# Experts' down weights in 8 KB runs through GpSimd's queue, and routing weights as two rounded parts

## What was changed

The down weights of an expert are laid on the partitions in another order: a partition now holds rows 2p and 2p+1, which lie side by side in memory (8 KB), where it held rows p and 128+p (two runs of 4 KB). The hidden values are written in the matching order by ScalarE's Silu and VectorE's product, with a stride of two on the side that is read. GpSimd issues the loads of the down weights, in a program that stands before the last norms of its own; SyncE keeps the gate and up weights. The three columns that `tensor_prepare` multiplies become six, of the rounded type: a rounded part, the rest that rounding left, and the token's number in one of them and again in the other; the product is one of rounded operands, and VectorE adds the two parts of a weight.

```diff
-        self.pair_route = spare[:, 64:64 + NT * 3 * pairs].rearrange("p (t a n) -> p t a n", t=NT, a=3)
+        self.pair_route = rounded("pair_route", self.work_base, 20480, NT, 6, pairs)
...
 def sync_pair(k, sp, n, first):
...
-    if not first:
-        sp.e.wait_ge(S["moe_down"].sem, n.times(2, -2))
-    for own, e in enumerate(experts):
-        sp.e.dma_start(k.down[s][:, 2 * own:2 * own + 2, :], down_v[bass.ds(e, 1)].rearrange("n p k c -> p (n k) c")).then_inc(
-            S[f"expert_down{s}_landed"].sem, 16)
...
 def tensor_prepare(k, e, n, b, pick):
-    for t in range(NT):
-        mm = e.matmul(k.bank[b][:, 0:3], flat(pick, t).bitcast(F32), k.pair_route[:, t, :, bass.ds(n.at, 1)].rearrange("p a n -> p (a n)"),
+    for t in range(NT):
+        mm = e.matmul(k.bank[b][:, 0:6], flat(pick, t), k.pair_route[:, t, :, bass.ds(n.at, 1)].rearrange("p a n -> p (a n)"),
                       start=(t == 0), stop=(t == NT - 1))
...
+def scalar_silu(k, e, h, b):
+    return e.activation(k.exp_hidden[h].rearrange("p (two n) -> p two n", two=2),
+                        k.bank[b][:, 0:k.D_EXP].rearrange("p (n two) -> p two n", two=2), ACT.Silu)
...
-    dve.e.tensor_copy(k.pair_route[:, :, 0:2, :], k.bank[u.b][:, NT * N_EXP:2 * NT * N_EXP].rearrange(
-        "p (t a n) -> p t a n", t=NT, a=2)).then_inc(dve.step(), 1)
+    route = k.bank[u.b][:, NT * N_EXP:2 * NT * N_EXP].rearrange("p (t a n) -> p t a n", t=NT, a=2)
+    dve.e.tensor_copy(k.pair_route[:, :, 0:2, :], route).then_inc(dve.step(), 1)
...
+        for a in (2, 5):
+            dve.e.tensor_scalar(k.pair_route[:, t, a, :], k.number[:, :].to_broadcast([P, N_EXP // 2]), float(P * t), None,
+                                ALU.add).then_inc(dve.step(), 1)
+    dve.own()
+    dve.e.tensor_tensor(k.pair_route[:, :, 3:5, :], route, k.pair_route[:, :, 0:2, :].bitcast(F32), ALU.subtract).then_inc(
+        dve.step(), 1)
...
 def vector_weights(k, e, x, b, room, signal):
     for own, rows in enumerate((slice(0, room), slice(room, P))):
-        e.tensor_copy(k.slot_weight[x][rows, :], k.bank[b][rows, own:own + 1]).then_inc(signal.sem, 1)
+        e.tensor_reduce(k.slot_weight[x][rows, :], k.bank[b][rows, own:own + 4:3], AX_X, ALU.add).then_inc(signal.sem, 1)
...
 def vector_hidden(k, e, h, b):
-    return e.scalar_tensor_tensor(k.exp_hidden[h], k.exp_hidden[h], k.slot_weight[h], k.bank[b][:, k.D_EXP:2 * k.D_EXP],
-                                  ALU.mult, ALU.mult)
+    own = k.exp_hidden[h].rearrange("p (two n) -> p two n", two=2)
+    up = k.bank[b][:, k.D_EXP:2 * k.D_EXP].rearrange("p (n two) -> p two n", two=2)
+    return e.scalar_tensor_tensor(own, own, k.slot_weight[h], up, ALU.mult, ALU.mult)
...
+        if (name, t) == ("post", 0):
+            pool.wait_ge(*k.uses["merged_turn", 3].emptied)
+            gpsimd_down(k, pool, Pair(0), first=True)
+        if (name, t) == ("post2", 0):
+            pool.wait_ge(*k.units["w_out_2", 1].done)
+            gpsimd_down(k, pool, Pair(1), first=True)
+            for number in range(2, k.N_EXP // 2):
+                gpsimd_down(k, pool, Pair(number), first=False)
...
+def gpsimd_down(k, pool, n, first):
+    S, s = k.S, n.slot
+    down_v = k.a["w_expert_down_2"][0].rearrange("e (p k) c -> e p (k c)", p=P)
+    experts = pair_experts(k, pool, n)
+    if not first:
+        pool.e.wait_ge(S["moe_down"].sem, n.times(2, -2))
+        pool.e.wait_ge(S["over_tensor"].sem, n.times(OVER_T, -OVER_T))
+    for own, e in enumerate(experts):
+        pool.e.dma_start(k.down[s][:, 2 * own:2 * own + 2, :].rearrange("p k c -> p (k c)"),
+                         down_v[bass.ds(e, 1)].rearrange("n p c -> p (n c)")).then_inc(
+            S[f"expert_down{s}_landed"].sem, 16)
```

More of the change, by code:

```diff
@@ L666, in sync_experts, with pair_experts @@
         sync_pair(k, sp, Pair(number), first=False)
+def pair_experts(k, engine, n):
+    if n.number < FIXED:
+        return [2 * n.number, 2 * n.number + 1]
+    engine.wait_ge(k.S["order_ready"], 1)
+    return [engine.e.value_load(k.order[0:1, c:c + 1], min_val=0, max_val=k.N_EXP - 1)
+            for c in (n.number, k.N_EXP // 2 + n.number)]
 def sync_pair(k, sp, n, first):
@@ L671, in sync_pair @@
     gu_v = k.a["w_expert_gu_2"][0].rearrange("e (p k) c -> e p (k c)", p=P)
[L672 to L678, removed]
+    experts = pair_experts(k, sp, n)
     if not first:
@@ L1915, in scalar_pair @@
     e.wait_ge(S["moe_gated"].sem, n.times(1, 1))
-    e.activation(k.exp_hidden[s], k.bank[n.banks[0]][:, 0:k.D_EXP], ACT.Silu).then_inc(S["moe_silu"].sem, 1)
+    scalar_silu(k, e, s, n.banks[0]).then_inc(S["moe_silu"].sem, 1)
     load = e.value_load(k.most[0:1, bass.ds(n.at, 1)], min_val=0, max_val=TESTED_MAX)
@@ L1947, in scalar_over @@
     e.wait_ge(T, n.times(OVER_T, x * T_BLOCK + 4))
-    e.activation(k.exp_hidden[2], k.bank[b[0]][:, 0:k.D_EXP], ACT.Silu).then_inc(done, 1)
+    scalar_silu(k, e, 2, b[0]).then_inc(done, 1)
     e.wait_ge(T, n.times(OVER_T, x * T_BLOCK + 5))
@@ L2591, in vector_sorted @@
         dve.step(), 1)
-    dve.e.tensor_copy(k.pair_route[:, :, 0:2, :], k.bank[u.b][:, NT * N_EXP:2 * NT * N_EXP].rearrange(
-        "p (t a n) -> p t a n", t=NT, a=2)).then_inc(dve.step(), 1)
+    route = k.bank[u.b][:, NT * N_EXP:2 * NT * N_EXP].rearrange("p (t a n) -> p t a n", t=NT, a=2)
+    dve.e.tensor_copy(k.pair_route[:, :, 0:2, :], route).then_inc(dve.step(), 1)
     dve.wait_ge(S["number_landed"], 16)
     for t in range(NT):
-        dve.e.tensor_scalar(k.pair_route[:, t, 2, :], k.number[:, :].to_broadcast([P, N_EXP // 2]), float(P * t), None,
-                            ALU.add).then_inc(dve.step(), 1)
+        for a in (2, 5):
[4 more added lines that the diff above has]
+        dve.step(), 1)
     dve.e.tensor_tensor(k.over_row, k.bank[u.b][0:1, (2 * NT + 1) * N_EXP:(2 * NT + 2) * N_EXP], k.room[0:1, :],
```

## What the kernel has to compute

```python
def swiglu_2(h, w_gu, w_down):
    gate, up = jnp.split(h @ w_gu, 2, axis=-1)
    return (jax.nn.silu(gate) * up) @ w_down

def moe_ffn(h, w_router, b_router, w_gu, w_down, w_sh_gu, w_sh_down):
    ...
    _, top_e = lax.top_k(sel, TOP_K)
    w = jnp.take_along_axis(scores, top_e, axis=1)
    w = w / jnp.sum(w, axis=-1, keepdims=True) * ROUTED_SCALE
    ...
    def expert_block(acc, blk):
        tok, wts, e = blk
        out = swiglu_2(h_pad[tok], w_gu[e], w_down[e])
        return acc.at[tok].add(out * wts[:, None].astype(out.dtype)), None
    ...
    return acc[:N] + swiglu_2(h, w_sh_gu, w_sh_down)
```

## Where the time went without the edit

| | before |
|---|---|
| median of 3 executions | 1394.75 us (1392.43 to 1399.56) |
| the profiled execution, its time | 1393.41 us |
| its span in the profile | 1391.7 us |
| TensorE busy | 1306.4 us, 94% |
| VectorE busy | 543.8 us, 39% |
| ScalarE busy | 451.4 us, 32% |
| GpSimd busy | 25.1 us, 2% |
| SyncE's DMA queue | 343.91 MB in 110920 packets |
| HBM traffic over the span | 251 GB/s |

### Profiler output for the unedited kernel

The page is one execution under the profiler, slowest core; times in us unless marked ns, Lnnn a source line. Parts: engine busy times, 40 slices in busy tenths (PEclk is TensorE's granted clock), DMA queues, the critical chain, the costliest instruction groups (busy, mean ns, idle before and its releaser), DMA issues.

```text
span 1391.7 us, 19361 instructions
## 1 busy us (share of the span) xinstructions
PE 1306.4 (94%) x7577; PEld 816.8 (59%) x7578; DVE 543.8 (39%) x943; ACT 451.4 (32%) x732; POOL 25.1 (2%) x60
## 2 busy tenths in 40 slices
PE   6999898899999999899998898999999999999996
PEld 4666576667677787678866545445444444454442
DVE  3425744365443545753556326122222222222222
ACT  3425533354544535464562012011111111111111
POOL 0000000010000000000000000000000000000000
PEclk9999999999999999999999998899999999999998
DMA  9873324255977556456520175399999999999990
GB/s 325 262 250 121 121 97 145 91 176 187 332 258 260 201 181 212 136 197 188 182 91 1 61 289 227 145 363 413 413 411 407 399 413 411 408 413 411 409 409 37
DMA packets 113389, 349.84 MB, mean 251 GB/s; under 512 B 6285, under 2 KB 33411, under 8 KB 105008
## 3 DMA queue, kind: packets, MB, share of 16 engines
q1 hardware_dynamic: 110920, 343.91, 66.1%
q10 hardware_dynamic: 2408, 5.11, 1.0%
HBM read 347.93 MB, written 1.07 MB: 251 GB/s over the span
## 4 chain that ended last, share of the span: by engine, by line
PE 87%; DVE 7%; ACT 3%; DMA 2%; issue 1%; ACTq 0%; POOL 0%; POOLq 0%; DVEq 0%; SPq 0%
PE bank L1360 16%; PE bank L850 10%; PE bank L852 10%; PE bank L851 10%; PE bank L1375 8%; PE bank L814 4%; PE bank L1383 3%; PE bank L1344 2%; PE bank L1175 2%; PE bank L1384 2%; PE bank L1345 2%; PE bank L880 2%; PE bank L830 1%; PE bank L1352 1%; PE bank L1232 1%
## 5 line engine op out<-in xcount | busy, mean ns | idle before, releaser
L2124 DVE TENSOR_TENSOR weights_low<-weights,ffn_split_weights_high 128x1024 fp32r<-128x1024 f32 x76 | 92.7, 1225 | 113.7 <-ACT ffn_split_weights_high L1633 113.7
L1360 PE MATMUL bank<-weights,mem_t 128*32 128x512 f32 (+1 forms) x992 | 113.2, 594 | 0.0
L1360 PE MATMUL bank<-work,mem_t 128*32 128x512 f32 (+1 forms) x992 | 113.2, 594 | 0.0
L1633 ACT ACTIVATE ffn_split_weights_high<-weights 128x1024 fp32r<-128x1024 f32 x76 | 80.2, 1058 | 91.7 <-PE bank L852 91.4
L2662 DVE TENSOR_TENSOR result_low<-bank,result 128x512 fp32r<-128x512 f32 x64 | 44.3, 692 | 126.0 <-ACT result L1939 126.0
L1916 ACT ACTIVATE work<-bank 128x256 f32<-128x256 f32 x32 | 12.3, 385 | 233.8 <-PE bank L1360 233.8
L2656 DVE SCALAR_TENSOR_TENSOR work<-work,small,bank 128x256 f32<-128x256 f32 x32 | 15.4, 481 | 176.5 <-ACT work L1916 176.5
L2124 DVE TENSOR_TENSOR weights_low<-weights,lat_split_weights_high 128x1024 fp32r<-128x1024 f32 x43 | 52.5, 1225 | 56.0 <-ACT lat_split_weights_high L1633 56.0
L1939 ACT ACTIVATE result<-bank 128x512 fp32r<-128x512 f32 x64 | 38.2, 597 | 109.6 <-PE bank L1375 109.6
L1360 PEld LDWEIGHTS bank<-work,mem_t 128*32 128x32 f32 (+1 forms) x992 | 31.9, 111 | 67.0 <-issue 66.8
L1360 PEld LDWEIGHTS bank<-weights,mem_t 128*32 128x32 f32 (+1 forms) x992 | 31.9, 111 | 67.0 <-issue 66.8
(11 more groups left out here) (400 smaller groups left out, 2400.0 us busy)
## 6 DMA issues: line engine op xcount, KB each, us to landing
work<-in_w_expert_gu SPq DMA_DIRECT2D x32, 2048.0 KB, 11.9
weights<-in_w_expert_gu SPq DMA_DIRECT2D x32, 2048.0 KB, 12.5
weights<-in_w_in SPq DMA_DIRECT2D x40, 1024.0 KB, 5.2
work<-in_w_expert_down SPq DMA_DIRECT2D x32, 1024.0 KB, 10.6
side_slot<-in_w_expert_down SPq DMA_DIRECT2D x32, 1024.0 KB, 8.7
side_slot<-in_w_ada SPq DMA_DIRECT2D x12, 2048.0 KB, 8.3
weights<-in_w_gate SPq DMA_DIRECT2D x22, 512.0 KB, 4.6
weights<-in_w_up SPq DMA_DIRECT2D x22, 512.0 KB, 5.5
```

Of the source, the lines that this page charges most:

```text
L1360: mm = e.matmul(k.bank[b][lo:hi, :], k.gathered[s][:, x, lo:hi], k.gu[s][:, own * k.KD + x, :], start=(x == 0), stop=(x == k.KD - 1))
L1633: act.e.activation(u.split.weights_high[:, chunk.at:chunk.at + STEP, :], k.slots[u.slot][:, c:c + STEP, :], ACT.Copy).then_inc(act.up(S["w ...
L2124: dve.e.tensor_tensor(low, k.slots[u.slot][:, c:c + STEP, :], high, ALU.subtract).then_inc(dve.up(S["weights_low"]), 1)
```

## Measured

New time over old: 0.9951, so close to no change.

| | before | after |
|---|---|---|
| median of 12 executions each | 1395.09 us | 1388.72 us |
| lowest to highest | 1392.18 to 1399.56 us | 1384.63 to 1392.76 us |
| ratio after / before | | 0.9951, 95% interval 0.9937 to 0.9965 |
| span of the profiled execution | 1391.7 us | 1386.9 us |
| granted clock, mean of that execution | 0.977 | 0.974 |

The kernel became 6.4 us faster (1395.09 - 1388.72), about half a per cent. In the page of the kernel after, these are the engines, the DMA queues (packets, MB, share of 16 engines) and two DMA issues; `q0` is GpSimd's queue.

A forecast was written before the change was run, and what follows sets the result against it. The prediction took TensorE to bound the experts' stage: 9 us saved by the routing product over 32 pairs, less about half a microsecond on VectorE, is about 8.5 us off 1394.75, so 1386 us, range 1380 to 1397.

The forecast's parts named there:

- TensorE sets the pace: Experts' stage: weights land 10.4 us after issue, some 12 us before TensorE reads them, so the transfers do not set the pace.
- better transfers alone buy nothing: Experts' stage: a better transfer of the weights alone gains no time, since they are there some 12 us early.
- the DMA engines could follow a faster pace: Experts' stage: if the DMA engines keep 409 GB/s, the lead covers most of the 9 us and the gain stays.
- the 12 us of lead: Experts' stage: a slot's gate and up weights are there some 12 us before the next product that reads them.
- The saving of a pair: Routing product on TensorE: two passes for four leave 0.24 of 0.53 us, saving 0.29 us a pair, 9 us over 32.
- Half a microsecond given back by VectorE ahead of the first pair: VectorE's new operations ahead of the first pair run once and may cost about half a microsecond.
- the strided hidden values hide: Experts' stage: the strided order of the hidden rows should hide under the scatter, with no size given.
- The sum: Whole kernel: the terms together take about 8.5 us off 1394.75 us, to 1386 us.
- The strongest way to the other side: Experts' stage: the second queue lowers the DMA rate from 409 to 390 GB/s, about 1407 us; chance of slower 0.12.

## Afterwards

### Why the prediction was right, and where a term was mis-sized

The main cause of the measured outcome is the routing product of two rounded passes. It shortened its place in TensorE's order from 0.53 to 0.31 us a pair, and TensorE sets the pace of the 32 pairs of experts. With this part alone the kernel took 1387.92 us against 1396.44, a ratio of 0.9940 (0.9924 to 0.9955); the whole change measured 0.9951 (0.9937 to 0.9965). The forecast range of 1380 to 1397 us holds the time before as well, so the time alone would not tell the account from no effect; what bears the account out is each part measured alone and the rows of TensorE's pairs.

- That TensorE sets the pace, although the DMA engines show a share of 1.00 in the same stretch: right. It was read from the weights' landing. They landed 10.4 us after their issue, and the product that reads them came some 23 us after it. With half of the gate and up weights not loaded, the DMA share fell to 0.74, and 30 pairs still took 454.85 us against 454.69.
- That better transfers alone buy nothing: right. With the 8 KB runs through GpSimd's queue alone the ratio was 0.9992 (0.9981 to 1.0003) and 30 pairs took 461.35 us against 461.58 before. The down weights landed 0.6 to 0.9 us sooner, with no engine waiting for them. The rate was 409 GB/s with two queues and 408 with one, as it must be while TensorE sets the pace. From 980 to 1340 us one queue's packets took 99.8% of the time of the 16 DMA engines, and those of two queues 66.3% and 32.2%, 98.5% in all: hardly any DMA time was won. The Trainium skill, in "DMA: Bandwidth & Descriptors", section "Issuing engines are not separate DMA queues", says that transfers started by different engines run on the same 16 DMA engines and interleave; these shares agree with it.
- That the DMA engines could follow a faster pace: right, and more than was claimed. The prediction let the 12 us of lead cover a rate that stays at 409 GB/s. In fact the rate rose to 416 GB/s with the pace, also with the routing product alone, one queue and 4 KB runs; the gate and up weights still landed after 10.2 to 10.3 us in one of the two slots (10.4 before) and 11.3 to 11.9 in the other (11.8 before).
- The saving of a pair, forecast as 0.29 us: too large; it measured 0.22 to 0.23. Here is the step that was mis-sized. The prediction took the whole place of the product (0.53 us) away and put two passes of 0.12 us in its stead. But 0.12 us is the distance between passes that follow one another, where a weight load of 0.19 us overlaps the one before it; the last load of the group runs its full length before the next product's loads begin. Four loads took 0.52 us and two took 0.30 (to the next product's loads 0.53 and 0.31), which is 0.11 us for each load but the last and 0.19 for that one. Taking two loads away removes 2 x 0.11 = 0.22 us, and not 0.53 - 0.24. Over 31 pairs the stage shrank by 7.09 us, where 9 was forecast for 32.
- Half a microsecond given back by VectorE ahead of the first pair: it came out so, though it was a guess that no row priced. From the experts' order to the first one-hot matrix it is 2.08 us against 1.59, of which the four copies of the token's number and the subtraction are the grown part.
- That the strided hidden values hide: right. ScalarE's Silu takes 385 ns as before and VectorE's product 480 against 481, so the order costs nothing even before it is hidden.
- The sum: 7.09 us over 31 pairs and 0.23 for the first, less 0.49, is 6.8 us, and the medians differ by 6.4 (1395.09 to 1388.72). Forecast were about 8.5 us to 1386; most of the rest is the 0.07 us a pair by which the saving was taken too large. The strongest way to the other side, a second queue that lowers what the DMA engines move, did not come about.

What stays open: how far the DMA engines are from their own limit. The runs show that they follow at 416 GB/s and that TensorE feels nothing of them down to 280; a faster TensorE was not tried.

### What to carry to other kernels

Where TensorE and the DMA engines both look full, compare when a load lands with when its slot is read next: here a lead of 12 us told that the transfers follow, and the share of 1.00 beside it did not tell that they set the pace. Cutting passes of a small product that stands in TensorE's order pays, even at three columns: here two passes with six columns took 0.31 us and four with three columns 0.53, so the loads were the cost and not the columns. Price it by what is taken away (passes removed times their distance) rather than by what is left, since the last load of a group was paid in full either way (0.19 us).

### What the runs showed of the hardware

- At the full granted clock a weight load of 128x128 takes 0.19 us, follows the one before it at 0.11 us within the routing product's group, and is not overlapped by the loads of 128x32 behind it: 0.30 us for two and 0.52 us for four until the next product begins.
- A load issued by GpSimd keeps it busy for 0.53 us (median of 64; 59.7 us in all against 25.1 before), a cost that nothing waits for here.
- Reading fp32 in PSUM with a stride of two costs neither ScalarE (385 ns) nor VectorE (480 ns) anything against the dense read (385 and 481 ns).
- The spread of the executions goes with the granted clock: of 12 executions of the changed kernel the one with a mean clock of 0.979 had a span of 1383.0 us and the one with 0.971 a span of 1391.1, so two single traces can hide or double a change of this size. One such stretch stands in the traces: from the first routing product to the second it took 20.87 us in the kernel after, with a granted clock of 0.86 and 0.50 from 890 to 900 us, and 17.62 us with the routing product alone changed, with 1.00 there.
